# The first norm's weights moved from x into the split of the matrices that read x, in slices

### What is the reference?

```python
def rms_norm(x, g):
    y = x * lax.rsqrt(jnp.mean(x * x, axis=-1, keepdims=True) + EPS)
    return y * g

a = rms_norm(x, g_mix_pre)          # x (tokens, 1024), g (1024,)
z = a @ w_in                        # w_in (1024, 3722): q, k, v, o, gates; q, k, v of the attention
```

### Which lines change?

The product of x with the norm's weights is taken out of VectorE's work, and ScalarE takes its high part from the loaded tile. For the jobs that read x, the weight of each feature is multiplied into the matrix while it is split. Since a block of 128 features has its own column of weights (one for each partition), each half is done in four slices. ScalarE has the weight as the scale of its copy. VectorE multiplies and subtracts in one instruction a slice. GpSimd first multiplies the loaded half in place, four instructions, waits for them, and then subtracts in one instruction as before.

```diff
@@ split_high
-            self.nc.scalar.activation(self.cut_of(j)[:, 0, half * n:half * n + n], buf[:, 0:n], ACT.Copy).then_inc(self.w_high, 1)
+            to = self.cut_of(j)[:, 0, half * n:half * n + n]
+            if j >= Weights.OUT:
+                self.nc.scalar.activation(to, buf[:, 0:n], ACT.Copy).then_inc(self.w_high, 1)
+                continue
+            for i, here in self.slices(j):
+                ins = self.nc.scalar.activation(to[:, here], buf[:, here], ACT.Copy, scale=self.gain_of(half, i))
+            ins.then_inc(self.w_high, 1)
@@ split_low
-            (engine or self.nc.vector).tensor_tensor(cut[:, 1, half * n:half * n + n], self.raw(p)[0][:, 0:n], cut[:, 0, half * n:half * n + n],
-                                         ALU.subtract).then_inc(self.w_split, 1)
+            of, at = self.raw(p)[0], slice(half * n, half * n + n)
+            high, low = self.cut_of(j)[:, 0, at], self.cut_of(j)[:, 1, at]
+            if j >= Weights.OUT:
+                (engine or self.nc.vector).tensor_tensor(low, of[:, 0:n], high, ALU.subtract).then_inc(self.w_split, 1)
+                continue
+            if engine is None:
+                for i, here in self.slices(j):
+                    ins = self.nc.vector.scalar_tensor_tensor(low[:, here], of[:, here], self.gain_of(half, i), high[:, here], ALU.mult, ALU.subtract)
+                ins.then_inc(self.w_split, 1)
+                continue
+            for i, here in self.slices(j):
+                ins = engine.tensor_scalar(of[:, here], of[:, here], self.gain_of(half, i), None, ALU.mult)
+            ins.then_inc(self.w_gained, 1)
+            self.gained += 1
+            waits.wait_ge(self.w_gained, self.gained)
+            engine.tensor_tensor(low, of[:, 0:n], high, ALU.subtract).then_inc(self.w_split, 1)
@@ stage_projections, scalar
                 def high(t):
-                    act.wait_ge(scaled, t + 1)
+                    act.wait_ge(x_in[t % XR], 16 * (t // XR + 1))
...
                 high(0)
+                act.wait_ge(gains_in, 16)
                 k.split_high(act, Weights.V_A)
@@ stage_projections, vector
-                def scale(t):
-                    n = sh.tiles[t][1]
-                    if t == 0:
-                        dve.wait_ge(gains_in, 16)
-                    dve.wait_ge(x_in[t % XR], 16 * (t // XR + 1))
-                    x = x_raw[t % XR][:, :, 0:n]
-                    nc.vector.tensor_tensor(x, x, k.gains[:, 0:KT].unsqueeze(2).to_broadcast([P, KT, n]), ALU.mult).then_inc(scaled, 1)
...
-                scale(0)
                 low(0)
+                dve.wait_ge(gains_in, 16)
                 k.split_low(dve, Weights.V_A)
                 for t in range(1, NT + 5):
-                    if t < NT:
-                        scale(t)
```

More of the change, by code:

```diff
@@ L156, in __init__ @@
         self.taken = []
+        self.gained = 0
     def sems(self, *names):
@@ L194, in cut_of, with slices, gain_of @@
         return self.w_cut[j % 2] if j < Weights.FFN else self.ffn_cut[(j - Weights.FFN) % len(self.ffn_cut)]
+    def slices(self, j):
+        cols = Weights.COLS[j]
+        return [(i, slice(i * cols, (i + 1) * cols)) for i in range(KT // 2)]
+    def gain_of(self, half, i):
+        at = half * (KT // 2) + i
+        return self.gains[:, at:at + 1]
     def split_high(self, act, j, left=None, halves=(0, 1)):
@@ L211, in split_low @@
             waits.wait_ge(self.w_high, p + 1)
-            cut = self.cut_of(j)
-            (engine or self.nc.vector).tensor_tensor(cut[:, 1, half * n:half * n + n], self.raw(p)[0][:, 0:n], cut[:, 0, half * n:half * n + n],
-                                         ALU.subtract).then_inc(self.w_split, 1)
+            of, at = self.raw(p)[0], slice(half * n, half * n + n)
[14 more added lines that the diff above has]
+            engine.tensor_tensor(low, of[:, 0:n], high, ALU.subtract).then_inc(self.w_split, 1)
     def cut(self, j):
@@ L255, in stage_projections @@
         x_in, tok_in = k.sems(*(f"p_x_in{i}" for i in range(XR))), k.sems(*(f"p_tok_in{i}" for i in range(XT)))
-        (gains_in, ident_in, power_set, ones_set, gates_set, scaled, x_high, x_low, squared, ms_done, rstd_done, diag_done, row_ready, row_kept, v_ready, vf_done,
+        (gains_in, ident_in, power_set, ones_set, gates_set, x_high, x_low, squared, ms_done, rstd_done, diag_done, row_ready, row_kept, v_ready, vf_done,
          v_high, v_low, unit_ready, kf_done, k_high, k_low, q_zero) = k.sems(
-            "p_gains_in", "p_ident_in", "p_power_set", "p_ones_set", "p_gates_set", "p_scaled", "p_x_high", "p_x_low", "p_squared", "p_ms_done", "p_rstd_done", "p_diag_done",
+            "p_gains_in", "p_ident_in", "p_power_set", "p_ones_set", "p_gates_set", "p_x_high", "p_x_low", "p_squared", "p_ms_done", "p_rstd_done", "p_diag_done",
             "p_row_ready", "p_row_kept", "p_v_ready", "p_vf_done", "p_v_high", "p_v_low", "p_unit_ready", "p_kf_done", "p_k_high", "p_k_low",
@@ L536, in _ @@
                 pool.wait_ge(power_set, 2)
+                pool.wait_ge(gains_in, 16)
                 for t in range(NT + 5):
@@ L2119, in build @@
         sb = lambda scope, n, s, t=F32: scope.enter_context(nc.sbuf_tensor(f"{sh.name}_{n}", s, t))
-        names = [*(f"w_in{i}" for i in range(RAWS)), *(f"ffn_in{i}" for i in range(FFN_RAWS)), "w_high", "w_split"]
+        names = [*(f"w_in{i}" for i in range(RAWS)), *(f"ffn_in{i}" for i in range(FFN_RAWS)), "w_high", "w_split", "w_gained"]
         k.stream_sems = [nc.alloc_semaphore(name=f"{sh.name}_{n}") for n in names]
-        k.w_in, k.ffn_in, (k.w_high, k.w_split) = k.stream_sems[0:RAWS], k.stream_sems[RAWS:RAWS + FFN_RAWS], k.stream_sems[RAWS + FFN_RAWS:]
+        k.w_in, k.ffn_in, (k.w_high, k.w_split, k.w_gained) = k.stream_sems[0:RAWS], k.stream_sems[RAWS:RAWS + FFN_RAWS], k.stream_sems[RAWS + FFN_RAWS:]
         k.w_raw = [sb(ctx, f"w_raw{i}", [P, RAW]) for i in range(RAWS)]
```

### Where does the old version spend its time?

The page is one execution under the profiler, slowest core; times in us unless marked ns, Lnnn a source line. Parts: engine busy times, 40 slices in busy tenths (PEclk is TensorE's granted clock), DMA queues, the critical chain, the costliest instruction groups (busy, mean ns, idle before and its releaser), DMA issues. The chain is left out here.

```text
span 778.2 us, 13786 instructions; the slowest of 8 cores (748.1 to 778.2 us)
## 1 busy us (share of the span) xinstructions
PE 678.7 (87%) x5654; PEld 495.0 (64%) x5661; DVE 418.9 (54%) x802; ACT 292.2 (38%) x559; POOL 168.2 (22%) x208
## 2 busy tenths in 40 slices
PE   1977997899977999999989986688779999999983
PEld 0544455677755568866656554488657777777882
DVE  3658234567743231436887775344577677664422
ACT  2644312455621210323444353444345444444300
POOL 1326310021000000002232132415533222220111
PEclk9999998789978998999999897578999999999996
DMA  6883222253423030131201202272126555665001
GB/s 199 262 252 103 52 84 68 81 142 89 138 60 99 1 82 1 69 112 58 55 7 60 92 14 81 61 234 108 56 85 216 183 166 165 215 234 199 2 19 49
DMA packets 27799, 82.74 MB, mean 106 GB/s; under 512 B 5641, under 2 KB 10658, under 8 KB 27436
## 3 DMA queue, kind: packets, MB, share of 16 engines
q1 hardware_dynamic: 26854, 78.92, 32.8%
q0 software_dynamic: 864, 2.76, 1.1%
HBM read 78.22 MB, written 3.45 MB: 105 GB/s over the span
## 5 line engine op out<-in xcount | busy, mean ns | idle before, releaser
L225 PE MATMUL share_f_ps<-share_f_h_in,share_f_w_cut 128*128 128x296 bf16 (+2 forms) x384 | 106.7, 282 | 6.7 <-DVE share_f_h_in L1971 3.4
L213 DVE TENSOR_TENSOR share_f_w_cut<-share_f_w_raw,share_f_w_cut 128x1024 bf16<-128x1024 f32 (+1 forms) x58 | 88.4, 1562 | 34.9 <-ACT share_f_w_cut L205 34.9
L226 PE MATMUL share_f_ps<-share_f_h_in,share_f_w_cut 128*128 128x296 bf16 (+2 forms) x384 | 106.7, 281 | 0.0
L227 PE MATMUL share_f_ps<-share_f_h_in,share_f_w_cut 128*128 128x296 bf16 (+2 forms) x384 | 106.6, 281 | 0.0
L213 POOL TENSOR_TENSOR share_w_cut<-share_w_raw,share_w_cut 128x1536 bf16<-128x1536 f32 (+1 forms) x20 | 53.2, 2663 | 117.7 <-ACT share_w_cut L205 117.7
L205 ACT ACTIVATE share_f_w_cut<-share_f_w_raw 128x1024 bf16<-128x1024 f32 (+1 forms) x60 | 65.5, 1134 | 32.9 <-PE share_f_ps L227 28.5
L225 PE MATMUL share_m_ps_u<-share_w_cut,share_x_hi 128*128 128x384 bf16 (+7 forms) x224 | 69.2, 309 | 3.7 <-PEq L165 3.7
L226 PE MATMUL share_m_ps_u<-share_w_cut,share_x_hi 128*128 128x384 bf16 (+7 forms) x224 | 69.0, 308 | 0.0
L227 PE MATMUL share_m_ps_u<-share_w_cut,share_x_lo 128*128 128x384 bf16 (+7 forms) x224 | 68.9, 308 | 0.0
L225 PE MATMUL share_f_ps<-share_f_hidden,share_f_w_cut 128*128 128x296 bf16 (+2 forms) x242 | 58.9, 260 | 0.0
L226 PE MATMUL share_f_ps<-share_f_hidden,share_f_w_cut 128*128 128x296 bf16 (+2 forms) x242 | 58.9, 260 | 0.0
(11 more groups left out here) (333 smaller groups left out, 1661.0 us busy)
## 6 DMA issues: line engine op xcount, KB each, us to landing
share_f_w_raw<-in_weights SPq DMA_DIRECT2D x44, 512.0 KB, 4.7
share_f_w_raw<-in_weights SPq DMA_DIRECT2D x16, 704.0 KB, 5.3
share_w_raw<-in_weights SPq DMA_DIRECT2D x10, 768.0 KB, 4.7
share_a_bias_then_probs<-in_share_bias SPq DMA_DIRECT2D x18, 413.0 KB, 3.2
share_w_raw<-in_weights SPq DMA_DIRECT2D x14, 512.0 KB, 4.2
share_p_x_tok_then_unit<-in_share_x_rows SPq DMA_DIRECT2D x9, 512.0 KB, 8.7
share_mix<-in_share_x_turned SPq DMA_DIRECT2D x6, 512.0 KB, 9.6
share_w_raw<-in_weights SPq DMA_DIRECT2D x4, 640.0 KB, 5.9
```

What stands on the lines that cost most here:

```text
L213: (engine or self.nc.vector).tensor_tensor(cut[:, 1, half * n:half * n + n], self.raw(p)[0][:, 0:n], cut[:, 0, half * n:half * n + n], ALU ...
L225: pe.matmul(out, w_hi, x_hi, start=first, stop=False, skip_group_check=True)
L226: pe.matmul(out, w_hi, x_lo, start=False, stop=False, skip_group_check=True)
L227: return pe.matmul(out, w_lo, x_hi, start=False, stop=last, skip_group_check=True)
```

### What were the times without the change?

| | |
|---|---|
| time, median of 3 runs | 778.73 us |
| lowest | 777.23 us |
| span of the profiled execution (core 2, the slowest of 8; others from 748.1) | 778.2 us |
| TensorE busy | 678.7 us, 87% |
| VectorE busy | 418.9 us, 54% |
| ScalarE busy | 292.2 us, 38% |
| GpSimd busy | 168.2 us, 22% |

### What was predicted before the run?

TensorE was taken to bound the kernel almost everywhere, so only what makes it wait counts. 778.7 - 4 (scaled values) + 1 (slices) + 1.5 (GpSimd's products) gave about 777 us, range 769 to 786 us.

### Did it help?

The edit cost 2.3% of the run time.

| | before | after |
|---|---|---|
| time, median | 781.8 us (4 runs) | 797.62 us (4 runs, 795.56 to 800.32) |
| ratio to before | | 1.0234, interval 1.0185 to 1.0283 |
| span of the profiled execution | 778.2 us (core 2) | 795.8 us (core 3) |
| VectorE busy | 418.9 us | 416.1 us |
| ScalarE busy | 292.2 us | 306.9 us |

The account below looks back on a forecast made before the run.

Parts of the forecast that it names:

- A loss of over 2 per cent: Whole kernel: slower by over 2%, chance 0.04, against 0.93 for within 2% and 0.03 for faster by over 2%.
- the scaled values, standing behind the product of a tile still in flight, held TensorE: At the start, while the values are made: without VectorE's product of x, some 4 of 7.6 us of waits come back.
- four slices cost a half 0.6 us more on ScalarE and 0.4 us more on VectorE: Matrix splitting: three more instructions' fixed cost on each engine; the first half is on the path, plus 1.0 us.
- GpSimd's product would take 2 to 3 us a half: GpSimd's in-place multiplication before its subtraction: an estimated 2 to 3 us more on each of 16 halves.
- all of GpSimd's added work would cost 1.5 us: All 16 halves: four shorter instructions let VectorE in between and TensorE stays busy, so 1.5 us in all.
- The strongest way to the other side: mLSTM heads' eight halves: VectorE held for most of GpSimd's added 2 to 3 us, little regained at start; near 790 us.

### Why was the prediction wrong?

The forecast was 777 us, 769 to 786; the change made the kernel slower by 2.34 per cent (1.85 to 2.83), to 797.62 us. A loss of over 2 per cent had been given a chance of 0.04. The main cause is the product by the norm's weights that the change gives to GpSimd for 16 half matrices. With these products alone left out the kernel took 784.0 us, 0.67 per cent over before: 1.67 points, some 13 us of 782, are theirs. The slices on ScalarE and VectorE, with what the clock did beside them, are another 1.03 points or 8 us (leaving the weights out altogether gave 0.9964 of before). Taking the product out of x gave 0.36 points or 3 us back. 13 + 8 - 3 = 18 us is the loss. (The three shares are differences of ratios taken in a row, so they add up of themselves, and the first two are uncertain by some 0.6 points each, the last by 0.5.)

Step by step:

- That the scaled values, standing behind the product of a tile still in flight, held TensorE, and that about 4 of 7.6 us would come back: right. TensorE's waits for them on core 2 fell from 7.6 to 0.9 us, more than forecast, and with the weights left out the stage of the values was 66.6 us in place of 70.2 us, mean of the cores.
- That four slices cost a half 0.6 us more on ScalarE and 0.4 us more on VectorE, 1.0 us at the start: right in size. ScalarE's high part went from 1.52 to 2.16 us, VectorE's low part from 1.85 to 2.25 us, and the first values began 1.2 us later in the mean of the cores. But the slices were priced at the start alone. In the stage of the mLSTM's values and gates, in which VectorE splits six more halves, the time was 2.2 to 3.7 us longer in every kernel with slices, and back at 124.2 us (124.0 us before) when they were taken out. It varies by 1.5 us among those kernels, so the size is rough. That term was missing.
- That GpSimd's product would take 2 to 3 us a half: too small. It took 3.9 us for 1024 columns and 5.6 us for 1536. The estimate was about the size of GpSimd's subtraction of two tensors (2.1 and 3.1 us) and had no row for a product of one.
- That all of GpSimd's added work would cost 1.5 us, as four short instructions let VectorE in between and TensorE is busy beside it: this is the step that failed, by about 12 us. It went wrong in three places. First, it asked only whether VectorE is held during the product, not what stands behind the product in GpSimd's own order. There stood the last tiles' inverse roots: on core 2, 0.57 us of work that VectorE got at 78.6 us instead of about 70 us, so that the keys began 6 us later although the values were through 2 us earlier. With the products of the keys' matrix alone left out, the stage of the values fell from 73.3 to 66.2 us and the kernel took 790.7 us. Second, it did not ask who needs the half at its end: at the end of one chain (ScalarE's high part, product, subtraction, twice) TensorE waited 4.8 us for the second mLSTM head's matrix on core 2. Third, the four instructions let VectorE in between only in part: in the heads VectorE's busy time was 119.1 us, and 112.0 us with the heads' products left out, for the same instructions. With these products alone left out, that stage fell from 170.8 to 165.0 us in the mean and on every core; the kernel took 793.0 us, with an interval (1.0101 to 1.0269) that overlaps that of the change. On the cores with few tiles TensorE's waits for GpSimd's part shrank (10.2 to 2.6 us on core 0); on the three cores with the most tiles there were none, and its waits for VectorE shrank (25.3 to 19.0 us on core 5).
- The strongest way to the other side was VectorE held up in the heads, with little coming back at the start, near 790 us. The direction was right, and the mechanism is one of the three, the one that counts on the cores with the most tiles. What it lacked is the delay at the keys and the wait for the second head's matrix. VectorE's busy time in the whole kernel hides it (416.1 us against 418.9 us), because the product of x was taken away in the same change: in the stage of the values VectorE was busy for 12.8 us less, and in the heads for 7.0 us more, mean of the cores. Where the product was one long instruction VectorE was busy for 123.1 us in the heads, and the kernel was no faster (802.65 us), although GpSimd's product took half the time.

The Trainium skill, in the section "SBUF: two separate sides" of SBUF — State Buffer, says that a VectorE instruction with two SBUF inputs and a GpSimd instruction that reads SBUF share a pair of ports as an exclusive lock for the whole instruction of whichever starts first. The rows agree: before the change a VectorE subtraction of 1024 columns, 1.22 us when alone, took 4.08 us beside a GpSimd instruction of 3.12 us that had started 0.13 us ahead of it. The Trainium skill, in the section "Engine selection" of GPSIMD Engine Reference, has GpSimd's operations of one input at roughly line rate and those of two inputs about twice as slow as VectorE's. Here it was the other way round: 1408 ns for 384 columns of the product with a weight per partition are 3.7 ns a column, and 3.1 us for 1536 columns of the subtraction are 2.0 ns; the same product as one operation of two tensors took 2.7 us for 1536 columns, 1.8 ns. The measurement decides.

What stays open: moving only the inverse roots ahead of the keys' second half did not help (802.0 us), since on core 2 the stores of the values then stood behind it; an order that puts both ahead was not tried. Why the clock in the heads was lower with one long product (20.6 us lost in place of 16.1 us) was not found. And how the gap of 8 us that the slices leave divides between their own durations and the clock (59.9 us lost without them, 63.3 us with them) was not separated.

### What carries over to other kernels?

Work given to an engine with much idle time is not free: look at what comes next in that engine's own order, and who waits for it. Half a microsecond of work that stood behind two products of over 5 us here delayed the keys by 6 us. Nor is it free for its neighbour: look at the busy time of the other engine stage by stage, since a sum over the kernel can hide a loss in one stage behind a gain in another. Before a product is folded into the weights, count the weights too: it left x as eight instructions of at most 1.2 us on VectorE (core 2), and came back as 64 instructions of 1.0 to 1.4 us on GpSimd. And when a chain of three engines makes a matrix just in time, lengthening one link by 4 to 6 us can show up as a wait at the first matrix that has no slack.

### What did the runs show of the hardware?

- GpSimd's tensor_scalar with a weight per partition, float32 in place, took 977 ns for 256 columns and 1408 ns for 384. Its tensor_tensor with the same weights broadcast took 1979 ns for 1024 columns and 2744 ns for 1536: the operation of two tensors was about twice as fast per column as that of one tensor and a scalar, and that is not the fixed cost of four instructions, since 128 more columns cost 431 ns (3.4 ns a column) in the one and 512 more cost 765 ns (1.5 ns a column) in the other.
- ScalarE's copy with a scale per partition cost about as much per column as without: 496 ns for 256 columns and 600 ns for 384 with it are 0.8 ns a column, 1253 ns for 1280 and 1516 ns for 1576 without are 0.9 ns. Slicing is what costs: 1280 columns took 1.85 us in four instructions (7.4 us busy for 16) and 1.25 us in one.
- Beside GpSimd's four products of 256 columns and the subtraction behind them, VectorE's taps of 512 columns took 991 ns in the mean of the heads on core 7; with the products left out, 856 ns.
